# Six tail weight tiles of a decoder layer are loaded during the differential heads, and the tail's ring has sixteen buffers instead of fourteen

## The diff under test

The ring of the tail gets 16 buffers. A list, `TAIL_SLOTS`, says which buffer each tile goes to: the first six tiles go to the buffers 4, 5, 7, 9, 14 and 15, the others follow. These six lie in memory that the differential heads do not use once the last dilated output is taken and the table of the differential heads is built. Some views of the differential heads move so that they begin at whole buffers. The first six loads wait only for these two events, and SyncE issues one of them behind each of six ring fills, from the 13th tile of the differential heads on; the other ten wait for the last differential head's output product, as before.

```diff
-TAIL_RAW = 14
+TAIL_RAW = 16
+TAIL_FREE = (4, 5, 7, 9, 14, 15)
+TAIL_SLOTS = TAIL_FREE + tuple(i for i in range(TAIL_RAW) if i not in TAIL_FREE)
...
-        df_raw, df_raw_h, df_bias, df_bias_h = (view(at, S) for at in (6256, 7280, 8304, 6256))
+        df_raw, df_raw_h, df_bias, df_bias_h = (view(at, S) for at in (6 * S, 7 * S, 8 * S, 6 * S))
         df_p = [view(at, S) for at in (2048, 3072)]
-        df_a, df_ph = view(10352, S), view(11376, S)
+        df_a, df_ph = view(10 * S, S), view(11 * S, S)
...
-        df_aT = view(12400, NB * (OWN + TURN_BLOCK)).rearrange("p (b q) -> p b q", q=OWN + TURN_BLOCK)
+        df_aT = view(12 * S, NB * (OWN + TURN_BLOCK)).rearrange("p (b q) -> p b q", q=OWN + TURN_BLOCK)
...
-            return raw[:, RING_AT["w", n] % RAW] if n < W_TAIL else tail_raw[:, (n - W_TAIL) % TAIL_RAW]
+            return raw[:, RING_AT["w", n] % RAW] if n < W_TAIL else tail_raw[:, TAIL_SLOTS[(n - W_TAIL) % TAIL_RAW]]
...
             def load(n):
-                if n < W_TAIL + TAIL_RAW:
+                if n < W_TAIL + len(TAIL_FREE):
+
+                    sp.wait_ge(tb_full, TURN["do", DIL_H - 1] + 1)
+                    sp.wait_ge(diff_table, 2)
+                elif n < W_TAIL + TAIL_RAW:
 
                     sp.wait_ge(tb_full, TURN["o", DIFF_H - 1] + 1)
...
             for i in range(to_own + DIL_H - 1, len(RING)):
                 fill_ring(i)
-            for n in range(W_TAIL, W_TAIL + TAIL_RAW):
+                ahead = i - RING_AT["w", W_DIFF + 12]
+                if 0 <= ahead < len(TAIL_FREE):
+                    load(W_TAIL + ahead)
+            for n in range(W_TAIL + len(TAIL_FREE), W_TAIL + TAIL_RAW):
                 load(n)
```

## The computation

```python
h = rmsnorm(x, mix_norm_g)
proj = h @ w_in                      # differential q/k/v, dilated q/k/v, two gates
o_diff = diff_attention(...)         # 8 heads, two softmax maps each
o_dil = dilated_mixer(...)           # 3 groups x 4 heads, 129 strided keys per query
g_diff, g_dil = split(sigmoid(gcols + b_gate))
y = g_diff * (o_diff @ w_branch_diff) + g_dil * (o_dil @ w_branch_dil)
x = x + y @ w_out
# cross-attention, 4 heads, into 256 memory tokens
q = rmsnorm(x, cross_norm_g) @ w_cq
mk, mv = split(rmsnorm(mem, mem_norm_g) @ w_ckv)
x = x + attention(q, mk, mv) @ w_co
# gated MLP, D_FF = 2816, causal depthwise convolution of width 3
a, b = split(rmsnorm(x, ffn_norm_g) @ w_up)
x = x + (gelu(causal_dwconv(a, conv_w, conv_b)) * b) @ w_down
return rmsnorm(x, final_norm_g)
```

## The kernel as it stood

| what | value |
|---|---|
| time, median of 3 executions | 746.59 us (745.74 to 755.67) |
| profiled execution, its own time | 744.94 us |
| its span on the slowest core (core 7) | 743.1 us |
| spans of the eight cores | 739.6, 732.0, 742.0, 732.9, 736.0, 742.2, 737.5, 743.1 us |
| TensorE busy | 699.0 us, 94% of the span |
| VectorE, ScalarE, GpSimd busy | 345.8, 206.9, 182.6 us |
| chain that ended last | TensorE 76%, DMA 11%, ScalarE 4%, VectorE 3% |
| DMA of the chain: `tail_raw` from the weight stream | 4% of the span |
| loads of `tail_raw` | 102 of 512.0 KB, median 7.6 us from issue to landing |
| HBM read | 118.05 MB |

### Its profile

The page is one execution under the profiler, slowest core; times in us unless marked ns, Lnnn a source line. Parts: engine busy times, 40 slices in busy tenths (PEclk is TensorE's granted clock), DMA queues, the critical chain, the costliest instruction groups (busy, mean ns, idle before and its releaser), DMA issues.

```text
span 743.1 us, 12161 instructions; the slowest of 8 cores (732.0 to 743.1 us)
## 1 busy us (share of the span) xinstructions
PE 699.0 (94%) x5049; PEld 647.5 (87%) x5049; DVE 345.8 (47%) x746; ACT 206.9 (28%) x447; POOL 182.6 (25%) x117
## 2 busy tenths in 40 slices
PE   5978998999999979999999999999997999999996
PEld 4868897999979968898889888899997979999985
DVE  1867242234637215545546454452220232667675
ACT  5566102342231003222132121322101123434343
POOL 2360430433600150070061041000100002444452
PEclk9989899999999999999999999999998999999999
DMA  8979689803607661020111102006899968898970
GB/s 251 324 204 231 180 220 281 240 1 82 175 18 224 185 198 57 1 114 1 58 69 46 57 1 114 30 13 204 256 318 324 324 230 276 269 320 286 319 236 29
DMA packets 43542, 125.65 MB, mean 169 GB/s; under 512 B 3936, under 2 KB 15072, under 8 KB 42976
## 3 DMA queue, kind: packets, MB, share of 16 engines
q1 hardware_dynamic: 34592, 117.54, 51.3%
q10 hardware_dynamic: 8896, 7.34, 3.5%
HBM read 118.05 MB, written 6.82 MB: 168 GB/s over the span
## 4 chain that ended last, share of the span: by engine, by line
PE 76%; DMA 11%; ACT 4%; DVE 3%; issue 2%; SPq 2%; POOL 1%; DVEq 0%; POOLq 0%; ACTq 0%
PE ps L1220 13%; PE ps L809 7%; PE ps L892 5%; PE ps L893 5%; PE ps L894 5%; PE ps L791 4%; PE ps L793 4%; PE ps L792 4%; DMA tail_raw<-w_stream 4%; DMA x_by_token<-attn 4%; PE ps L965 3%; PE ps L1031 3%; PE ps L823 2%; PE ps L1069 2%; PE ps L952 2%
## 5 line engine op out<-in xcount | busy, mean ns | idle before, releaser
L1220 PEld LDWEIGHTS ps<-xg,tail_raw 128*128 128x128 f32 x832 | 96.3, 190 | 1.4
L1220 PE MATMUL ps<-xg,tail_raw 128*128 128x130 f32 x832 | 97.2, 275 | 0.0
L672 POOL TENSOR_SCALAR w_hi<-raw 128x1024 fp32r<-128x1024 f32 x24 | 29.3, 1222 | 227.2 <-PE ps L894 123.1
L892 PE MATMUL ps<-w_hi,h_hi 128*128 128x256 f32 x256 | 73.4, 287 | 4.2 <-POOL w_lo L674 4.2
L893 PE MATMUL ps<-w_lo,h_hi 128*128 128x256 f32 x256 | 73.2, 286 | 0.0
L894 PE MATMUL ps<-w_hi,h_lo 128*128 128x256 f32 x256 | 73.1, 286 | 0.0
L809 PE MATMUL ps<-h_own,raw 128*128 128x130 f32 x576 | 68.2, 275 | 1.3 <-DVE qp_lo L1480 1.0
L809 PEld LDWEIGHTS ps<-h_own,raw 128*128 128x128 f32 x576 | 66.6, 190 | 2.6 <-issue 2.1
L674 POOL TENSOR_TENSOR w_lo<-raw,w_hi 128x1024 fp32r<-128x1024 f32 x26 | 64.8, 2494 | 11.5 <-ACT w_hi L1861 9.5
L762 POOL TENSOR_TENSOR d_lo<-tail_raw,d_hi 128x1024 fp32r<-128x1024 f32 x22 | 52.9, 2404 | 52.5 <-ACT d_hi L2168 52.5
L1806 DVE TENSOR_TENSOR mm<-cv,ab 128x128 f32<-128x128 f32 x22 | 48.5, 2203 | 29.5 <-ACT cv L2161 29.5
(11 more groups left out here) (296 smaller groups left out, 1465.5 us busy)
## 6 DMA issues: line engine op xcount, KB each, us to landing
tail_raw<-w_stream SPq DMA_DIRECT2D x102, 512.0 KB, 7.6
raw<-w_stream SPq DMA_DIRECT2D x84, 512.0 KB, 6.4
x_by_token<-attn ACTq DMA_DIRECT2D x8, 512.0 KB, 8.4
wk<-w_stream SPq DMA_DIRECT2D x8, 512.0 KB, 10.9
raw<-x_by_token SPq DMA_DIRECT2D x8, 512.0 KB, 5.2
attn<-x SPq DMA_DIRECT2D x6, 512.0 KB, 9.9
attn<-mem SPq DMA_DIRECT2D x2, 512.0 KB, 7.0
x_more<-x SPq DMA_DIRECT2D x2, 512.0 KB, 15.0
```

The lines of the kernel that those rows point to most:

```text
L892: pe.matmul(out_ap, hi[:, k, tokens], w_hi[:, place, k, :], start=(k == 0), stop=False)
L1220: last = pe.matmul(ps[:, pair_bank(key), j * Q:(j + 1) * Q], raw_tile(n)[:, k, :], source[:, k, :], start=(k == 0), stop=(k == NK - 1))
```

## On the chip

New time over old: 0.9876, so faster.

| | before | after |
|---|---|---|
| time, median of 22 executions each | 749.07 us (743.5 to 761.73) | 735.98 us (732.87 to 791.37) |
| ratio after/before | | 0.9876, 95% interval 0.9847 to 0.9905 |
| profiled execution: span of the slowest core | 743.1 us (core 7) | 735.5 us (core 5) |
| spans of the eight cores | 732.0 to 743.1 us | 721.2 to 735.5 us |

The ratio compares undisturbed executions alone, so it is not the quotient of the two medians. The gain by the ratio is 1.24% of 746.6 us, or 9.3 us, with an interval of 7.1 to 11.4 us. The forecast was a gain of 8.8 us.

A forecast was written before the change was run, and what follows sets the result against it. From the branch projections on, the prediction took the kernel as a race between TensorE and one queue of 0.5 MB weight tiles. Its terms gave 746.6 - 7.3 - 1.5 = 737.8 us, predicted as 738 us, range 733 to 743.

The forecast's parts named there:

- The stall in the output projection: Output projection, 128 matmuls on y: a 7.3 us stall behind a late tail tile, taken away whole by the 9.8 us lead.
- the queue was too full, and not only badly ordered: Start of the tail: DMA engines full at shares 0.99 and 1.01, a tile costing about 1.63 us of the queue.
- the early loads cost nothing: Differential heads, before the tail: early loads wait for nothing late and fill an empty queue, so nothing is added.
- The feed-forward part: Feed-forward part, queue near full: two more buffers give 3.3 us of reserve, of which 1.5 us is counted as gain.
- the strongest way to a slower kernel: Feed-forward part: cores arrive together, weights under 300 GB/s, TensorE stalls the 7 us won, a ring load is held up; 748 us.

## Review

### Why the prediction was right in its sum, and wrong in one of its terms

**The main cause.** The change took two different waits out of the tail. With the six early loads alone (a ring of fourteen) the 128 matmuls of the output projection fell from 20.15 us on average to 14.2, and the feed-forward part stayed at 110.4. With the sixteen buffers alone (nothing loaded early) the output projection still took 19.4 us, and the feed-forward part fell from 110.8 to 106.0. With both, the tail fell from 208.2 to 197.3 us on the average of the cores, by 10.9 us: 5.95 in the output projection, 4.7 in the feed-forward part, 0.25 at the end. The measured time fell by 1.24%, 9.3 us (7.1 to 11.4).

**The stall in the output projection: right.** The forecast read that the same 128 matmuls took 14.2 us on one operand and 21.5 us on the next, and took the difference of 7.3 us as a stall behind a full queue that six tiles of 1.63 us, 9.8 us, would remove. They did, on all cores. 7.3 us was the term of one core; the eight had 4.4 to 7.3 us, 5.95 on average. It was not all waiting. The windows of TensorE on tail tiles on that core (core 7, the slowest before) show it (stretch, length, busy us of PE and PEld, granted clock, DMA share, GB/s):

```profile
559.50:564.00 4.50, 0.12 (x2) 0.09 (x1) 0.85 0.99 321
564.00:568.00 4.00, 4.00 (x19) 4.00 (x20) 0.50 1.02 347
568.00:572.00 4.00, 4.00 (x31) 4.00 (x31) 0.81 1.00 314
572.00:577.30 5.30, 5.30 (x50) 5.30 (x49) 1.00 1.02 291
```

TensorE waited for 4.4 us, and when the tile came its clock was at the lower of its two levels, 0.50 or 1.2 GHz, from 564 to 568 us, with 19 matmuls where 36 fit (4.0 us at 0.112 us each). So 7.3 us are 4.4 us without work and 2.9 us at the lower clock: a wait costs more than its length.

**That the queue was too full, and not only badly ordered: right.** The 2 MB of memory keys and values stood ahead of the late tile. With them moved behind the output projection's tiles, in the kernel before, the output projection fell to 14.2 us as well, but the cross-attention behind it rose from 43.6 to 47.2 us, and the time by the ratio fell by 0.3% only (0.04 to 0.5%). With six tiles taken out of the full stretch and fourteen buffers the output projection fell to 14.2 us too, and the cross-attention stayed at 43.6 us.

**That the early loads cost nothing: right as far as it can be seen.** The tail began at 529.9 us on average before and at 530.2 us after. In the five experiments it began at 527.9 and 530.4 us without early loads, and at 529.3 to 529.8 us with them. The loads did not go into the stretch at 480 to 500 us that the forecast named as idle: on core 7 they were issued from 315.4 to 347.0 us.

**The feed-forward part: the term was mis-sized, and its mechanism was incomplete.** The forecast took two more buffers for 3.3 us of reserve against a queue that is nearly full, and counted 1.5 us of it, since TensorE was busy for 24.84 of 25 us in the window it had read. They were worth 4.2 us on that core and 4.7 on average. Two steps failed:

- The busy share hid the loss. In that window of 25 us the pairs of the kernel before started at 675.51, 680.47, 685.72, 690.67 and 695.96 us: 4.95 us is the usual step, and two of them took 5.25 and 5.29. In all, the steps of that core lost 4.2 us, most of it at two places outside the window, near 658 and 705 us. "Perfetto Trace Analysis" of the Trainium skill says, in the section "Identifying the Most-Contended Engine", that the busy share of matmuls is not a good measure of the distance to the roofline; this trace agrees, with 24.84 of 25 us busy where 0.6 us of pace was lost.
- The wait near 658 us was read as a queue that is full. That left out that the load could not be asked for earlier. The chain of that core before, with a DMA wait of 6.26 us among the lines left out:

```profile
654.31 3.59 PE ps L1220 x32
...
664.20 0.03 ACT d_hi L2168
...
665.17 0.30 ACT cv L2161
...
665.49 2.46 DVE mm L1806
...
668.52 0.30 DVE m_lo L1810
...
668.95 0.47 PE ps L1318
...
670.56 3.58 PE ps L1220 x32
```

The pair that starts at 654.31 ends at 657.90, and the load of a `down` tile is issued at 657.92, into the buffer that this pair gave back. It lands at 664.18. The tiles come in threes (`a`, `b`, `down`), one three for each step of 4.95 us, so in a ring of fourteen the `down` tile of step s takes the buffer of the `a` tile of step s-4. ScalarE, however, wants to round it (bring it into the form that the matmul takes) at step s-5 already, and the GELU that the next product needs stands behind this rounding in ScalarE's program. In a ring of sixteen the tile takes the buffer of the `b` tile of step s-5, one step earlier. "TensorE: Matmul & The Clock Gate" of the Trainium skill says under "Architectural detail: the array is 16× 32×32, not 1× 128×128" that ScalarE's queue is strictly first in, first out; the chain agrees, the GELU starting at 665.17, behind the tile that landed at 664.18.

How long the load took to land counted too. The two waits on this core's chain, 6.26 us at 657.92 and 6.80 us at 704.71, cost 1.4 and 1.9 us of pace. Between 675 and 700 us, going by the starts of ScalarE's rounding, the `down` tiles landed 5.0 to 5.7 us after the pair that released them had ended, and a step lost 0.3 us at most. So the full queue that the forecast saw has a part in it; the late release left no room for a landing that takes much longer than a step.

Two runs show that the moments of release and of use decide, and not the number of buffers in reserve. With fourteen buffers and the early loads, and ScalarE rounding each `down` tile one step later, the feed-forward part took 106.0 to 106.1 us on all cores, down from 110.4. With fifteen buffers it took 106.4 us on average, 106.0 to 106.3 on six of the eight cores, where half the reserve would have left about 108; three cores still had a DMA wait of 8.2 to 10.5 us on a `down` tile on their chains, so the landing time was not wholly covered.

**That the gain would be given back in the feed-forward part, the strongest way to a slower kernel: it did not happen.** After the change the pairs follow each other every 4.95 us there to the end, with the DMA engines at 0.95 and 315 GB/s from 675 to 700 us.

**Why the sum held all the same.** 7.3 + 1.5 = 8.8 us was forecast, against 5.95 + 4.7 + 0.25 = 10.9 us in the tail and 9.3 us of time. One term was read from a core above the average, the other was about a third of what it was, and the two errors offset each other in part; that the sum came so close is in that measure luck. The gain of the tail lies inside the interval of the gain in time, 7.1 to 11.4 us, so no loss elsewhere is needed to explain the difference, and none is shown. The start of the tail varies by some 9 to 14 us from core to core in one execution (523.8 to 538.2 us in the one profiled after), and the slowest core sets the time, so the time is less exact than the tail.

### What to carry to other kernels

Bring weights forward into a stretch where the DMA engines have room, and count the gain at the place where the next stage starves; a reordering within the full stretch handed 3.6 of 5.95 us on to the next stage here. When tiles of several kinds share a ring, work out for each kind which tile's buffer it inherits, when that one is released, and which in-order engine is already waiting for it, and compare the time that is left with the time that a load takes to land: the number of buffers modulo the pattern can matter more than their number, and taking the tile one step later on that engine can do the same as more buffers. Read a steady loop by the distance between its steps, not by busy shares.

### What the hardware showed beyond what was expected

- After a wait of 4.4 us TensorE's granted clock was 0.50 from 564 to 568 us and 0.81 from 568 to 572, so that a wait of 4.4 us cost 7.3. With the wait moved to the cross queries, 3.1 us of waiting were followed by 32 matmuls in 6.78 us, where 3.6 are usual.
- SyncE itself can be held up by issuing: behind 14 tile loads and the residual's load, the issue of the memory keys took 11.36 us before (from 537.82 us on, core 7), and the load of the late tile, next but one in SyncE's program, was issued at 549.92 us. After the change, with ten tile loads ahead of it there, that issue took 7.4 to 10.5 us and no stall came of it. Moved behind the tiles of the output projection, in the kernel before, it took 0.4 to 1.0 us.
- With all eight cores loading, the DMA engines of the slowest core moved 314 to 321 GB/s at a share of 0.99 to 1.01 before, and 316 to 318 GB/s at 1.00 to 1.01 after, in the 20 us windows from 540 to 580 us.
